# Expert loop of a decoder trunk: gate and up weights in runs of 1024 columns, SiLU products 512 wide, both gathers at the last run

### What does this kernel compute?

```python
def moe_swiglu(x, router_w, router_b, w_gate_up, w_down):
    t = x.reshape(256, 1024)
    gates = ...                       # (256, 8), zero outside the top 2 of each position
    out = 0
    for e in range(8):
        g, u = jnp.split(t @ w_gate_up[e], 2, axis=-1)      # (1024, 2 * 3584)
        out = out + gates[:, e:e + 1] * ((jax.nn.silu(g) * u) @ w_down[e])   # (3584, 1024)
    return out
```

### What was edited?

The columns of an expert's gate and up weights are taken in runs: a gate run and then an up run of the same 1024 columns (512 for the last pair), two PSUM banks of 512 columns per run, each half of weights multiplied into both. A load is one transfer of whole runs. SiLU reads a gate bank and frees it, the product is taken from an up bank; both are 512 wide, in rings of two. Two transposed tiles follow each gate run. Both halves of the gather stand behind the last up run, gT ahead of the last eT, and ScalarE and VectorE split both gathered halves right after the last eT. A constant that is no longer used goes away (left out below).

```diff
...
@@ -169,22 +168,25 @@
     loop = Plan(len(plan.names), plan.part)
     add = loop.add
 
-    def gu(b):
-        add([("gu", b)], [(("egu", b, c), True, None) for c in range(2) for _ in range(2)])
+    def gu(r):
+        _, _, cols = RUNS[r]
+        add([("gu", r, n) for n in range(cols // BLK)],
+            [(("egu", r, c), True, None) for c in range(KD * cols // CHUNK) for _ in range(2)])
 
     def down(k):
         lo, hi = EPIECES[k]
         add([("edn", k, n) for n in range(2)], [(("edn", c), True, None) for c in range(lo, hi) for _ in range(2)])
 
-    gu(0)
-    for b in range(1, EBLK):
-        gu(b)
-        if b % 2 == 0:
-            add([("eT", b // 2 - 1)])
-        if b == EPIECES[0][1] + 1:
+    for i in range(EGRP):
+        gu(2 * i)
+        if i > 0:
+            add([("eT", 2 * i - 2)])
+            add([("eT", 2 * i - 1)])
+        gu(2 * i + 1)
+        if i == 2:
             down(0)
-    add([("eT", EBLK // 2 - 1)])
     add([("gT",)])
+    add([("eT", EJ - 1)])
     down(1)
     for t in range(TT):
         for n in range(2):
@@ -198,6 +200,9 @@
              ("pT", 1), ("pT", 2), ("oT", 1), ("pT", 3), ("oT", 2), ("oT", 3)]
 FPIECE_END = (4, 8, 11)
 EPIECES = ((0, 8), (8, 14))
+RUNS = [(g, c0, cols) for c0, cols in ((0, 1024), (1024, 1024), (2048, 1024), (3072, 512)) for g in range(2)]
+EGRP = len(RUNS) // 2
+EJ = FE // BLK
 TRUNK, EXPERT = make_plan()
 PLAN, LOOP = TRUNK.names, EXPERT.names
 AT = {name: i for i, name in enumerate(PLAN)}
@@ -327,6 +332,8 @@
         fa = Area()
         sil = fa.cut(4 * 256).rearrange("p (b n) -> p b n", b=4)
         h1 = fa.cut(4 * 256).rearrange("p (b n) -> p b n", b=4)
+        sil_e = sil.rearrange("p (j b) n -> p j (b n)", j=2)
+        h1e = h1.rearrange("p (j b) n -> p j (b n)", j=2)
         xTf = fa.cut(KD * T).rearrange("p (k n) -> p k n", k=KD)
         fa.at = max(fa.at, xa.at)
         tri = fa.cut(P)
@@ -561,10 +568,14 @@
             if kind == "c":
                 _, name, l, n0 = src
                 return 8, [(0, tiles(a[name][l])[:, :, n0:n0 + 256])]
-            if kind in ("fgu", "egu"):
+            if kind == "egu":
+                _, r, c = src
+                g, c0, cols = RUNS[r]
+                k = CHUNK // cols
+                return k, [(0, tiles(a["moe_w_gate_up"][0, e])[:, k * c:k * c + k, g * FE + c0:g * FE + c0 + cols])]
+            if kind == "fgu":
                 _, b, c = src
-                w, f = (a["ffn_w_gate_up"][0], FF) if kind == "fgu" else (a["moe_w_gate_up"][0, e], FE)
-                return 4, [(256 * g, tiles(w)[:, 4 * c:4 * c + 4, g * f + 256 * b:g * f + 256 * b + 256])
+                return 4, [(256 * g, tiles(a["ffn_w_gate_up"][0])[:, 4 * c:4 * c + 4, g * FF + 256 * b:g * FF + 256 * b + 256])
                            for g in range(2)]
             c = src[1]
             w = a["ffn_w_down"][0] if kind == "fdn" else a["moe_w_down"][0, e]
@@ -1034,32 +1045,36 @@
                     return half_hi[:, u % HSLOTS, :], half_lo[:, u % HSLOTS, :], ECHUNKS[u][3]
 
                 for name in LOOP:
-                    if name[0] == "gu":
-                        b = name[1]
-                        if b == 0:
+                    if name[0] == "gu" and name[2] == 0:
+                        r = name[1]
+                        _, _, cols = RUNS[r]
+                        if r == 0:
                             pe.wait_ge(xg_lo_ready, it * 2 + 2)
-                        o = lbegin(name)
-                        for c in range(4):
+                        os = [lbegin(("gu", r, n)) for n in range(cols // BLK)]
+                        per = HALF // cols
+                        for c in range(KD // per):
                             w_h, w_l, done = loaded()
-                            for k in range(2):
-                                kk = 2 * c + k
-                                w = slice(k * BLK, (k + 1) * BLK)
-                                ins = three(o, xg_hi[:, kk, :], xg_lo[:, kk, :], w_h[:, w], w_l[:, w], kk == 0,
-                                            kk == KD - 1)
-                            ins.then_inc(part_done if done[0] == "part" else mm_done, 1)
-                        if b == EBLK - 1:
-
+                            for k in range(per):
+                                kk = per * c + k
+                                for n, o in enumerate(os):
+                                    w = slice(k * cols + n * BLK, k * cols + (n + 1) * BLK)
+                                    ins = three(o, xg_hi[:, kk, :], xg_lo[:, kk, :], w_h[:, w], w_l[:, w], kk == 0,
+                                                kk == KD - 1)
+                                    if kk == KD - 1:
+                                        ins.then_inc(mm_done, 1)
+                            if done[0] == "part":
+                                ins.then_inc(part_done, 1)
+                        if r == len(RUNS) - 1:
                             pe.wait_ge(pick_ready, it + 2)
                             pe.wait_ge(ga_read, it * 2 + 2)
-                            gather(0)
+                            for i in range(2):
+                                gather(i)
                     elif name[0] == "eT":
                         i = name[1]
                         o = lbegin(name)
-                        pe.wait_ge(h1_ready, it * EBLK + (h1_0 + 2 * i + 2))
-                        for b in range(2):
-                            for f in range(2):
-                                ins = pe.transpose(o[:, (2 * b + f) * P:(2 * b + f + 1) * P],
-                                                   h1[:, (2 * i + b) % 4, f * P:(f + 1) * P], ident[:, :])
+                        pe.wait_ge(h1_ready, it * EJ + (h1_0 + i + 1))
+                        for f in range(4):
+                            ins = pe.transpose(o[:, f * P:(f + 1) * P], h1e[:, i % 2, f * P:(f + 1) * P], ident[:, :])
                         ins.then_inc(mm_done, 1)
                     elif name[0] == "gT":
                         o = lbegin(name)
@@ -1073,7 +1088,7 @@
                         os = [lbegin(("edn", piece, n)) for n in range(2)]
                         for f in range(2 * (hi - lo)):
                             if f % 4 == 0:
-                                pe.wait_ge(a_lo_ready, it * (EBLK // 2) + (a_0 + (lo // 2 + f // 4 + 1)))
+                                pe.wait_ge(a_lo_ready, it * EJ + (a_0 + (lo // 2 + f // 4 + 1)))
                             w_h, w_l, done = loaded()
                             stop = f == 2 * (hi - lo) - 1
                             for n in range(2):
@@ -1083,8 +1098,6 @@
                                     ins.then_inc(mm_done, 1)
                             if done[0] == "part":
                                 ins.then_inc(part_done, 1)
-                        if piece == 1:
-                            gather(1)
                     elif name[0] == "add":
                         _, t, n = name
                         o = lbegin(name)
@@ -1309,7 +1322,7 @@
                 xg_high(i)
             act.wait_ge(over_ready, 1)
             most = act.value_load(over[0:1, 0:1], min_val=0, max_val=T)
-            h1_0, a_0 = 2 * FBLK, FBLK + L * H
+            sil_0, h1_0 = 2 * FBLK, 2 * FBLK
 
             def expert(it):
                 nxt = [HSLOTS]
@@ -1326,31 +1339,29 @@
 
                 for name in LOOP:
                     i = LAT[name]
-                    if name[0] == "gu":
-                        b = name[1]
-                        act.wait_ge(h1_ready, it * EBLK + (h1_0 + b - 3))
+                    if name[0] == "gu" and RUNS[name[1]][0] == 0:
+                        j = name[1] + name[2]
                         o = lresult(name)
-                        nc.scalar.activation(sil[:, b % 4, :], o[:, 0:256], ACT.Silu).then_inc(sil_ready, 1)
+                        act.wait_ge(h1_ready, it * EJ + (h1_0 + max(0, j - 1)))
+                        nc.scalar.activation(sil_e[:, j % 2, :], o[:, 0:512], ACT.Silu).then_inc(sil_ready, 1)
+                        act.wait_ge(sil_ready, it * EJ + (sil_0 + j + 1))
+                        act.sem_inc(bank_free[i % RING_BANKS], 1)
                     elif name[0] == "eT":
                         o = lresult(name)
                         j = name[1]
                         f = 4 * j if 2 * j < EPIECES[0][1] else 4 * j - 2 * EPIECES[1][0]
                         nc.scalar.activation(e_hi[:, f:f + 4, :].rearrange("p f n -> p (f n)"), o[:, 0:512],
                                              ACT.Copy).then_inc(a_hi_ready, 1)
+                        if j == EJ - 1:
+                            for k in range(2):
+                                act.wait_ge(ga_done, it * 2 + (3 + k))
+                                xg_high(k)
                     elif name[0] == "edn" and name[1] == 0:
                         o = lresult(name)
                         n = name[2]
```

(32 more changed lines are left out.)

### Where does the old version spend its time?

One profiled execution on the slowest core, in us unless ns is written; L12 is line 12 of the kernel. 1 busy time (PEld: TensorE's weight loads), 2 busy tenths in 40 slices (PEclk: granted clock), 3 DMA queues, 4 the chain that ended last, 5 costly groups with the idle time before them and its releaser, 6 DMA issues.

```text
span 2004.5 us, 27433 instructions
## 1 busy us (share of the span) xinstructions
PE 1813.9 (90%) x8555; PEld 1478.2 (74%) x8555; DVE 1623.0 (81%) x2078; ACT 1088.9 (54%) x1274; POOL 294.5 (15%) x590
## 2 busy tenths in 40 slices
PE   6667789999989667989799999999999999999996
PEld 6436667788878356778688888888888888888885
DVE  6999975555556999754798898988989889898997
ACT  5111244344442111433477777777878778787785
POOL 4722210099400222110100000000000000000000
PEclk9888898999999888989899999999999999999998
DMA  6223253345553323442799999999999999999994
GB/s 211 77 84 125 86 178 127 126 148 189 189 168 105 106 88 122 136 159 87 242 369 353 328 375 320 369 359 328 370 326 369 359 326 375 324 367 361 325 373 156
DMA packets 355167, 480.42 MB, mean 240 GB/s; under 512 B 11628, under 2 KB 295684, under 8 KB 355092
## 3 DMA queue, kind: packets, MB, share of 16 engines
q1 hardware_dynamic: 353536, 476.10, 70.3%
q0 software_dynamic: 736, 2.13, 0.4%
q10 hardware_dynamic: 820, 1.26, 0.2%
HBM read 478.40 MB, written 1.05 MB: 239 GB/s over the span
## 4 chain that ended last, share of the span: by engine, by line
PE 40%; DVE 12%; issue 6%; ACT 2%; DVEq 0%; POOL 0%; POOLq 0%; ACTq 0%
PE ps L723 12%; PE ps L725 12%; PE ps L724 12%; DVE w_lo L639 7%; PE ps L1094 1%; PE ps L1061 1%; DVE a_lo L1912 1%; DVE w_lo L618 1%; DVE arena L1904 1%; DVE arena L1922 0%; ACT w_hi L636 0%; ACT arena L1343 0%; PE ps L1007 0%; PE ps L943 0%; PE ps L726 0%
## 5 line engine op out<-in xcount | busy, mean ns | idle before, releaser
L723 PE MATMUL ps<-w_hi,x_hi 128*128 128x512 f32 x1264 | 510.4, 404 | 99.3 <-DVE w_lo L618 95.3
L724 PE MATMUL ps<-w_lo,x_hi 128*128 128x512 f32 x1264 | 499.6, 395 | 0.0
L725 PE MATMUL ps<-w_hi,x_lo 128*128 128x512 f32 x1264 | 499.5, 395 | 0.0
L639 DVE TENSOR_TENSOR w_lo<-ring,w_hi 128x1024 fp32r<-128x1024 f32 x294 | 344.4, 1225 | 31.7 <-ACT w_hi L636 20.1
L723 PEld LDWEIGHTS ps<-w_hi,x_hi 128*128 128x128 f32 x1264 | 242.7, 192 | 153.8 <-issue 105.3
L618 DVE TENSOR_TENSOR w_lo<-ring,w_hi 128x2048 fp32r<-128x2048 f32 x97 | 225.3, 2333 | 119.9 <-ACT w_hi L615 117.3
L615 ACT ACTIVATE w_hi<-ring 128x2048 fp32r<-128x2048 f32 x97 | 185.8, 1916 | 250.9 <-PE ps L725 160.0
L636 ACT ACTIVATE w_hi<-ring 128x1024 fp32r<-128x1024 f32 x288 | 288.6, 1053 | 21.5 <-PE ps L725 19.0
L725 PEld LDWEIGHTS ps<-w_hi,x_lo 128*128 128x128 f32 x1264 | 241.9, 191 | 52.3
L724 PEld LDWEIGHTS ps<-w_lo,x_hi 128*128 128x128 f32 x1264 | 242.9, 192 | 50.4 <-issue 1.7
L723 PE MATMUL ps<-w_hi,a_hi 128*128 128x512 f32 x696 | 274.2, 394 | 3.3 <-DVE w_lo L618 3.3
(11 more groups left out here) (269 smaller groups left out, 2405.8 us busy)
## 6 DMA issues: line engine op xcount, KB each, us to landing
ring<-in_moe_w_gate_up SPq DMA_DIRECT2D x214, 512.0 KB
trigT<-in_moe_w_gate_up SPq DMA_DIRECT2D x112, 512.0 KB
trigT<-in_moe_w_down SPq DMA_DIRECT2D x40, 1024.0 KB
ring<-in_moe_w_down SPq DMA_DIRECT2D x40, 1024.0 KB
memT<-in_moe_w_gate_up SPq DMA_DIRECT2D x64, 512.0 KB
v<-in_moe_w_gate_up SPq DMA_DIRECT2D x64, 512.0 KB
ring<-in_w_in SPq DMA_DIRECT2D x28, 1024.0 KB
ring<-in_ffn_w_gate_up SPq DMA_DIRECT2D x44, 512.0 KB
```

Source lines behind the costliest of these rows:

```text
L639: self.eng.tensor_tensor(lo, src, hi.bitcast(F32), ALU.subtract).then_inc(low_done[self.who], 1)
L723: pe.matmul(o, hi, w_h, start=start, stop=False)
L724: pe.matmul(o, hi, w_l, start=False, stop=False)
L725: return pe.matmul(o, lo, w_h, start=False, stop=stop)
```

### How fast was the old version?

| | |
|---|---|
| median of 3 runs | 2004.56 us (2003.07 to 2006.22) |
| profiled execution | 2006.34 us, span 2004.5 us |
| TensorE (PE) busy | 1813.9 us (90%) |
| VectorE (DVE) busy | 1623.0 us (81%) |
| ScalarE (ACT) busy | 1088.9 us (54%) |
| granted TensorE clock, mean | 0.952 |
| VectorE, one product of 256 columns / one subtraction of 512 from a bank | 0.41 us / 0.69 us |
| ScalarE, one weight split of 1024 | 1.05 us |
| VectorE, one weight split of 1024 | 1.22 us |
| HBM read | 478.40 MB, 239 GB/s over the span |

### Did it help?

Change in run time: +1.2%.

The changed kernel takes 2029.73 us (median of 4 runs, 2025.47 to 2032.49) against 2005.31 us before (4 runs), a ratio of 1.0122 with a 95% interval of 1.01 to 1.0143: 24.4 us slower. Its profiled execution took 2031.31 us with a span of 2029.6 us.

The account below looks back on a forecast made before the run. The prediction took TensorE to bound the expert loop; uncovered adds, less two vanishing 0.24 us idle stretches, cost 1.9 to 2.1 us per expert, some 16 us over eight, on 2005.31 us: 2021 us forecast, range 2009 to 2032.

Parts of the forecast that it names:

- TensorE bounds the expert loop: In the expert loop, TensorE is busy for 797.05 of 800 us at full clock, so other engines' savings lie off its path.
- wider runs and larger transfers have next to nothing to give there: In the expert loop, longer column runs may ease transfers and wide SiLU products free about 1 us of VectorE, but TensorE doesn't wait.
- the idle time before the last transposes: Each expert's 0.24 us of TensorE idling before the last transposes was counted among what the loop can gain.
- VectorE would return to its splits 3.5 to 3.7 us behind the first down product: At the last down piece, VectorE returns later than the earlier 3.25 us, with the second subtraction ahead of its splits.
- TensorE idle 2.3 to 2.6 us for the adds: Before the combining products, TensorE idles 2.3 to 2.6 us because no gather covers VectorE's adds of the down halves.
- The net price of it: Per expert, 2.3 to 2.6 us of idle TensorE less two stretches of 0.24 us: 1.9 to 2.1 us.
- times eight some 16 us: Over the eight experts, the net idle time of 1.9 to 2.1 us each sums to some 16 us.
- The upper part of the range: Up to 2032 us: two SiLU calls and two transpose copies in a row could starve TensorE of split weights.
- The way to the other side: VectorE leaves its splits about 2 us earlier, both idle stretches vanish, kernel at 2000 us; chance of faster by over 0.2%: 0.08.

### Why was the prediction right, and the term that it lacked?

The main cause of the 24.4 us is the place of the second gather. With it put back behind the last down product, and all else of the change kept, the kernel took 2002.01 us, 0.998 of before (0.9969 to 0.999); with it moved alone, in the kernel before, 2035.5 us. It used to keep TensorE busy for 1.95 us while VectorE added the halves of the down product, for which the combining products wait. The period below is the time from one expert's combining products to the next's.

- That TensorE bounds the expert loop, and that wider runs and larger transfers have next to nothing to give there, was right: TensorE was busy for 797 of 800 us. With the second gather put back the period was 125.36 us against 125.71 us, and of these 0.35 us the stretch with the gate and up products gave 0.12 us (104.18 against 104.30 us).
- That the idle time before the last transposes, 0.24 us, would vanish was right: no wait is left there in the changed kernel.
- That VectorE would return to its splits 3.5 to 3.7 us behind the first down product, and TensorE idle 2.3 to 2.6 us for the adds, came out with 3.74 us, just above the first range, and 2.49 us.
- The net price of it, 1.9 to 2.1 us per expert, was slightly too high. Where the clock stayed up the period rose by 1.70 us, from 125.71 to 127.41 us, which makes 14 us and not 16 us over eight experts. The gate and up products, 0.12 us shorter, are a part of the difference.
- The step that failed is the sum itself, "times eight some 16 us": it priced the idle time as idle time alone. In six of eight experts of the profiled execution TensorE's granted clock fell from 1.00 to 0.50 (2.4 to 1.2 GHz) behind it, and the four combining products, eight matmul records, took 5.40 instead of 3.70 us: 6 x 1.70, or 10 us. With a useless repeat of the gather in the idle place the clock stayed at full in all eight experts, and the kernel took 2018.72 us, 11 us less than the changed one, with more work on TensorE. The longer period (8 x 1.70, or 14 us) and the clock (10 us) together make the 24 us; that both factors are 1.70 us is chance.
- That the range, 2009 to 2032 us, held the 2029.73 us is in part luck. The point forecast of 2021 us was 8.7 us low: 10 us for want of the clock, less some 2 us by which the wait was overpriced. The upper part of the range stood there for another reason, that two SiLU calls and two copies in a row could starve TensorE of split weights. This did not happen: in the changed kernel TensorE waits in an expert only for the adds.
- The way to the other side, that wide products let VectorE leave its splits some 2 us earlier and both waits vanish, did not come. It left them 0.49 us later, counted from the first down product (17.37 against 16.88 us), since between its return and the adds it makes the same twelve splits in 13.63 us. What does bring VectorE back earlier is the gT copy, which the change puts ahead of the last subtraction: with the gather moved in the kernel before, where the copy stands behind it, VectorE returned after 4.17 instead of 3.74 us, and the wait for the adds was 2.89 instead of 2.49 us.

The Trainium skill, "TensorE: Matmul & The Clock Gate", section "Part 1: The HAM clock gate", says that the default state is throttled and activity releases it, with 1.2 and 2.4 GHz as the two states. The trace agrees: the granted clock is 0.50 from 1240 to 1242 us, behind the idle stretch, and 1.00 again from 1244 us, once the products of the next expert run.

### What carries over to other kernels?

Independent work of the bounding engine that stands between a product and the consumer of its result is a cover: before moving it, look at which engine works meanwhile, and when that work ends (here 1355.88 us, against 1353.75 us for the last product). An idle stretch of TensorE can have two prices, its length and the slow matmuls behind it, so count both; here 2.5 us of idling cost 1.7 us more in six of eight experts. Where a wait can't be taken away, even useless matmuls in it can pay, but real work in that place, as before, pays twice. And a small operation that waits for nothing, as the gT copy of 0.42 us, is best put in a wait ahead of the chain and not behind it.

### What did the runs show of the hardware?

In these kernels the fall of the clock went with the length of TensorE's idle stretch, but not with that alone. With idle stretches of 1.18 and 1.56 us, or of 0.71 us, per expert it fell in none of eight experts, with 2.49 us in six, and with 2.89 us in all eight. What spared the two experts at 2.49 us (combining products at 1367.08 and 1752.76 us, with the same wait) isn't shown by the runs. The fall shows late: the granted clock is still 1.00 from 1237 to 1238 us, while TensorE idles, 0.76 in the next two microseconds, in which the combining products already run, and then 0.50. The price of a fall is therefore the slow matmuls behind the idle stretch: the combining ones, eight records of 512 columns in full float32, took 5.40 us against 3.70 us.

The kernel with half the packets (185388 instead of 355167), and with rows of 4 KB (2 KB in the last pair of runs) instead of 1 KB in the gate and up loads, had a DMA share of 0.90 in the loop instead of 1.03, and with the gather put back of 0.93 at the same 350 GB/s. It gave no more than 0.12 us per expert, since TensorE didn't wait for loads.
